# A decoder layer: the first norm, its modulation and the first two input products in another order

### What does this kernel compute?

```python
c_act = jax.nn.silu(c)
mod = (c_act @ w_ada[l] + b_ada[l])[:, None, :]
sh1, sc1, g1, sh2, sc2, g2 = jnp.split(mod, N_MOD, axis=-1)
h = rmsnorm(x, norm1_g[l]) * (1 + sc1) + sh1
z = h @ w_in                     # in mixer: six groups of columns
u, gb, gc, v, ga, gg = jnp.split(z, IN_SPLITS, axis=-1)
...
x = x + g1 * y
h = rmsnorm(x, norm2_g[l]) * (1 + sc2) + sh2
x = x + g2 * (jnp.square(jax.nn.relu(h @ w_ff1[l])) @ w_ff2[l])
```

### Which lines change?

- Loads: the weight of the first unit is issued before the second block of `w_ada` (it stood after it), and the second unit's weight before the third block (it stood after the fourth). The loads of the old states, which GpSimd issues, wait until the first block of `w_ada` has landed.
- The samples' rows of `x` are transposed with the small vectors, apart from the states; the states are transposed after the second column product.
- The root is taken in two parts, on columns 0 to 5 of the sums and on the rest, by ScalarE alone (scale and bias inside the root); the diagonals of the first six blocks are written in between.
- The norm is spread before the first column product. One row of `h` is finished (`h_pre`, `h_high`, `h_low`) before the next begins.
- The products of the first unit follow row by row, the tiles 0 and 1 ahead of tile 2; those of the second unit are put behind given rows. Columns are made two rows ahead, where it was three and more.

The core of the diff:

```diff
-COLS_AHEAD = 3
+SECOND_AT = {2: (0,), 3: (1,), 4: (2, 3), 5: (4,), 6: (5,), 7: (6, 7)}
...
             load_ada(0)
+            load_w(0)
             load_ada(1)
-            load_w(0)
-            load_ada(2)
-            load_ada(3)
             load_w(1)
-            for q in range(4, KD + ADA_SLOTS):
+            for q in range(2, KD + ADA_SLOTS):
                 load_ada(q)
...
+            pool.wait_ge(ada_loaded[0], 32)
             pool.dma_start(st_pool[:], state_pool.rearrange("l b t n -> (l b t) n")).then_inc(st_loaded, 16)
...
             pool.wait_ge(const_ready, made)
-            low(0, 0, 8)
             pool.wait_ge(rstd_ready, NT)
...
+            low(0, 0, 8)
             for k in range(KD):
-                if k == LAG:
-                    low(1, 1, 8)
                 pool.wait_ge(gains_ready, k + 1)
                 sample_h(A1, 0, k, k + 1)
+                if k == 1:
+                    low(1, 1, 8)
...
+            for i in range(3):
+                x_sum(i)
+            act.wait_ge(c_loaded, 32)
+            nc.scalar.activation(csig[:], crow[:], ACT.Sigmoid).then_inc(csig_ready, 1)
+            act.wait_ge(xs_loaded, 16)
+            row_sum(KD, slice(0, S), xsrow[:])
+            for i in range(3, 6):
+                x_sum(i)
+            row_root(slice(0, 6)).then_inc(first_root, 1)
+            x_sum(6)
+            x_sum(7)
+            row_root(slice(6, R)).then_inc(root_ready, 1)
+            for t in range(NT):
+                spread_copy(1, CHUNK_AT["norm1"], t)
             cols_to_rows(0)
+            act.wait_ge(tps_read, 4)
+            cols_bias(0)
             high_of(0)
-            spread_copy(1, CHUNK_AT["norm1"], 0)
-            act.wait_ge(tps_read, 3)
-            cols_bias(0)
-            spread_copy(1, CHUNK_AT["norm1"], 1)
-            spread_copy(1, CHUNK_AT["norm1"], 2)
+            h_high(0)
             cols_to_rows(1)
-            for k in range(KD):
+            copy_states(0)
+            for k in range(1, KD):
+                cols_bias(k)
+                if k == 1:
+                    copy_states(1)
+                h_high(k)
                 if k + 1 < KD:
-                    cols_bias(k + 1)
-                h_high(k)
-                if k + 2 < KD:
-                    cols_to_rows(k + 2)
+                    cols_to_rows(k + 1)
                 if k == 1:
                     high_of(1)
...
             for k in range(KD):
                 cols_gain(k)
-                if k == 0:
-                    dve.wait_ge(rstd_ready, NT)
                 h_pre(k)
-                if k:
-                    h_low(k - 1)
-            h_low(KD - 1)
+                h_low(k)
...
+                    for t in range(NT):
+                        spread(1, CHUNK_AT["norm1"], t)
                     pe.wait_ge(quarters_ready, 1)
-                    pe.wait_ge(tps_read, 3)
+                    pe.wait_ge(tps_read, 4)
                     modulate_cols(0)
-                    spread(1, CHUNK_AT["norm1"], 0)
                     transpose_cols(0)
-                    spread(1, CHUNK_AT["norm1"], 1)
-                    spread(1, CHUNK_AT["norm1"], 2)
                     modulate_cols(1)
+                    turn_states()
                     freed(n - 2)
-                    freed(n - 1)
-                    products_of_two(0, [chunk_of(n), chunk_of(n + 1)], COLS_AHEAD, cols_and_sample)
+                    for k in range(KD):
+                        if k + 1 < KD:
+                            transpose_cols(k + 1)
+                        cols_step(k, 0, chunk_of(n))
+                        if k + 2 < KD:
+                            modulate_cols(k + 2)
+                        for later in SECOND_AT.get(k, ()):
+                            if later == 0:
+                                freed(n - 1)
+                            cols_step(later, 1, chunk_of(n + 1))
```

More of the change, by code:

```diff
@@ L49, in plan @@
         chunk(("x", i), "V")
-    chunk("states", "V")
     chunk("norm1", "-")
+    chunk("states", "-")
     for c in range(CONV_C):
@@ L108 @@
 ADA_AFTER = {1: 4, 2: 4, 3: 3, 4: 3, 5: 2}
-COLS_AHEAD = 3
+SECOND_AT = {2: (0,), 3: (1,), 4: (2, 3), 5: (4,), 6: (5,), 7: (6, 7)}
 TAPS = {"ga": (19, 18, 9), "u": (4, 4), "v": (7, 7, 2), "gc": (5, 5, 2), "gb": (5, 5, CK + 1)}
-LAG = 2
 HT = 262
@@ L475, in decoder_trunk @@
         root_ready = sem("root_ready")
+        first_root = sem("first_root")
         diag_ready = sem("diag_ready")
@@ L833, in _ @@
                     const(nc.gpsimd.memset(head_rc[half, g // 2, t:t + 1], 1.0 / (t + 1)))
+            pool.wait_ge(const_ready, 4)
+            for g in range(4):
+                h = 64 * (g % 2)
+                pool.dma_start(pw[h:h + 64, g // 2, h:h + 64], pool_w[0, g]).then_inc(pw_loaded, 16)
+            pool.wait_ge(ada_loaded[0], 32)
             pool.dma_start(st_pool[:], state_pool.rearrange("l b t n -> (l b t) n")).then_inc(st_loaded, 16)
@@ L840, in _ @@
                 pool.dma_start(st_conf[:, i, :], conf_rows[i * 120:(i + 1) * 120, :]).then_inc(st_loaded, 16)
[L841 to L844, removed]
             def low(u, slot, n):
@@ L875, in _ @@
             pool.wait_ge(const_ready, made)
-            low(0, 0, 8)
             pool.wait_ge(rstd_ready, NT)
-            pool.wait_ge(freed_v, FREED_V[CHUNK_AT["states"]])
+            pool.wait_ge(tps_read, 4)
             link(nc.gpsimd.tensor_tensor(hs[:], xT[:, :, T:N], wk[0][:, T:N].unsqueeze(1).broadcast_to([P, KD, S]),
                                          ALU.mult))
+            low(0, 0, 8)
             for k in range(KD):
-                if k == LAG:
-                    low(1, 1, 8)
                 pool.wait_ge(gains_ready, k + 1)
                 sample_h(A1, 0, k, k + 1)
+                if k == 1:
+                    low(1, 1, 8)
             for u in range(2, U_FF - 2):
@@ L994, in _, with x_sum, row_root @@
             act.dma_start(xsrow[:], x_sample.rearrange("s a d -> (s a) d")).then_inc(xs_loaded, 16)
+            sums = 0
             def row_sum(i, rows, src):
-                if i:
-                    act.wait_ge(sumsq_ready, i)
-                nc.scalar.activation(wk[1][rows, 0:D], src, ACT.Square, accum_out=sumsq[rows, i:i + 1]
+                nonlocal sums
+                if sums:
+                    act.wait_ge(sumsq_ready, sums)
+                nc.scalar.activation(wk[2][rows, 0:D], src, ACT.Square, accum_out=sumsq[rows, i:i + 1]
                                      ).then_inc(sumsq_ready, 1)
[L1003 to L1007, removed]
+                sums += 1
+            def x_sum(i):
                 act.wait_ge(x_loaded[i], 16)
                 row_sum(i, slice(0, P), xrow[:, i, :])
-            act.wait_ge(xs_loaded, 16)
-            row_sum(KD, slice(0, S), xsrow[:])
+            def row_root(cols):
+                act.wait_ge(sumsq_ready, sums)
+                return nc.scalar.activation(rstd[:, cols], sumsq[:, cols], ACT.Sqrt, bias=eps[:], scale=1.0 / D)
             def high(u, slot, n, nth, prev_chunk):
@@ L1028, in root @@
             def root(n):
-                act.wait_ge(ms_ready, n)
+                act.wait_ge(ms_ready, n - 1)
                 nc.scalar.activation(rstd[:], rstd[:], ACT.Sqrt).then_inc(root_ready, 1)
@@ L1057, in cols_bias, with copy_states @@
                                          bias=b_adaT[:, j:j + 1]).then_inc(cols_biased, 1)
[L1059 to L1065, removed]
+            def copy_states(part):
+                m = CHUNK_AT["states"]
+                act.wait_ge(psum_full, m + 1)
+                if part == 0:
+                    nc.scalar.activation(dc[:, :, 0:256], chunk_of(m)[:, :, 0:256], ACT.Copy).then_inc(st_copied, 1)
+                else:
+                    nc.scalar.activation(dc[:, 0:POOL_C, 256:376], chunk_of(m)[:, 0:POOL_C, 256:376], ACT.Copy
+                                         ).then_inc(st_copied, 1)
@@ new lines, in _ @@
+            act.wait_ge(const_ready, 7)
+            for i in range(3):
[10 more added lines that the diff above has]
+            row_root(slice(6, R)).then_inc(root_ready, 1)
@@ L1463, in _, with copy_x @@
                                     ).then_inc(quarters_ready, 1)
-            for i in range(KD):
+            def copy_x(i):
                 n = CHUNK_AT[("x", i)]
-                if i == 4:
-                    dve.wait_ge(csig_ready, 1)
-                    nc.vector.tensor_tensor(csig[:], crow[:], csig[:], ALU.mult).then_inc(c_ready, 1)
                 dve.wait_ge(psum_full, n + 1)
@@ L1484, in mean_squares, with diagonal, sample_diagonal @@
                         ins.then_inc(ms_ready, 1)
+            def diagonal(dst, i0, i1):
+                nc.vector.tensor_tensor(dst[:, i0 * P:i1 * P].rearrange("p (i n) -> p i n", n=P),
+                                        ident[:].unsqueeze(1).broadcast_to([P, i1 - i0, P]),
+                                        rstd[:, i0:i1].unsqueeze(2).broadcast_to([P, i1 - i0, P]), ALU.mult
```

(88 more changed lines are left out.)

### What did one profiled run look like?

How to read it: one execution, slowest core, us unless ns; L and a number is a source line. 1 busy time by engine, 2 the same in 40 slices (tenths; PEclk the granted TensorE clock), 3 DMA queues, 4 the chain that set the end, 5 groups by cost and what they waited for, 6 DMA issues and landing times.

```text
span 1053.4 us, 19256 instructions
## 1 busy us (share of the span) xinstructions
PE 1026.3 (97%) x7811; PEld 996.0 (95%) x7811; DVE 826.8 (78%) x1188; ACT 436.2 (41%) x640; POOL 233.8 (22%) x248
## 2 busy tenths in 40 slices
PE   6999999999999999999999999999999999999997
PEld 5687899999999989999999999999999999999997
DVE  5677799984577977776777677699988988988865
ACT  6441222212355566555545555564343442432222
POOL 3720000000011400000000000045554554555500
PEclk8799999999999999999999999999999999999999
DMA  9979833442335642644444534487545445325213
GB/s 282 323 238 357 238 89 81 99 95 58 82 82 161 160 113 86 187 153 145 150 143 129 176 112 153 159 274 229 164 124 183 137 128 179 107 82 203 99 41 122
DMA packets 118258, 161.21 MB, mean 153 GB/s; under 512 B 6953, under 2 KB 80120, under 8 KB 116105
## 3 DMA queue, kind: packets, MB, share of 16 engines
q1 hardware_dynamic: 112279, 146.26, 43.1%
q0 software_dynamic: 5808, 13.17, 6.9%
q10 hardware_dynamic: 82, 0.55, 0.2%
HBM read 110.41 MB, written 37.44 MB: 140 GB/s over the span
## 4 chain that ended last, share of the span: by engine, by line
PE 83%; DVE 6%; DMA 4%; issue 2%; SPq 2%; ACT 1%; POOL 0%; POOLq 0%; DVEq 0%; ACTq 0%
PE banks L2503 27%; PE banks L2611 24%; PE banks L2245 22%; PE banks L2651 3%; PE banks L2265 2%; DMA plain<-in_w_ada 1%; SPq L626 1%; DMA plain<-in_w_ff 1%; PE banks L2393 1%; DVE split L2064 1%; DMA plain<-plain 1%; DMA plain<-in_w_in 1%; PE banks L2371 1%; PE banks L2680 0%; DVE xT L2108 0%
## 5 line engine op out<-in xcount | busy, mean ns | idle before, releaser
L2503 PE MATMUL banks<-split 128*128 128x262 f32 x2688 | 332.4, 286 | 4.9 <-DVE xT L1665 1.9
L2503 PEld LDWEIGHTS banks<-split 128*128 128x128 f32 x2688 | 330.0, 190 | 7.2 <-DVE xT L1665 2.1
L2611 PE MATMUL banks<-split 128*128 128x258 f32 x2352 | 283.3, 283 | 3.3 <-DVE xT L2108 1.6
L2611 PEld LDWEIGHTS banks<-split 128*128 128x128 f32 x2352 | 282.6, 189 | 3.9 <-issue 2.1
L2245 PEld LDWEIGHTS banks<-split 128*128 128x128 f32 x1629 | 256.9, 188 | 5.1 <-issue 3.4
L2245 PE MATMUL banks<-split 128*128 128x344 f32 x1629 | 260.8, 321 | 0.3 <-DMA split<-plain 0.3
L953 POOL TENSOR_TENSOR split<-plain,split 128x512 fp32r<-128x512 f32 x98 | 149.0, 1545 | 448.1 <-ACT split L1212 448.1
L1212 ACT ACTIVATE split<-plain 128x1024 fp32r<-128x1024 f32 x120 | 112.6, 949 | 178.7 <-PE banks L2611 138.3
L2111 DVE TENSOR_TENSOR xT<-xT,banks 128x516 f32<-128x516 f32 x180 | 123.1, 686 | 28.0 <-PE banks L2611 23.3
L1605 DVE SCALAR_TENSOR_TENSOR plain<-plain 128x1023 f32<-128x1023 f32 (+14 forms) x90 | 114.2, 1269 | 2.9
L2064 DVE TENSOR_TENSOR split<-plain,split 128x524 fp32r<-128x524 f32 x106 | 96.8, 918 | 2.1 <-ACT split L1305 1.9
(11 more groups left out here) (259 smaller groups left out, 812.1 us busy)
## 6 DMA issues: line engine op xcount, KB each, us to landing
plain<-hid_home SPq DMA_DIRECT2D x106, 262.0 KB, 3.5
hid_home<-xT SPq DMA_DIRECT2D x102, 262.0 KB, 3.5
plain<-in_w_ff SPq DMA_DIRECT2D x18, 1024.0 KB, 6.5
plain<-in_w_ada SPq DMA_DIRECT2D x16, 1024.0 KB, 7.9
plain<-in_w_ff SPq DMA_DIRECT2D x56, 256.0 KB, 3.8
plain<-in_w_in SPq DMA_DIRECT2D x17, 512.0 KB, 5.3
plain<-in_w_ada SPq DMA_DIRECT2D x16, 512.0 KB, 6.9
split<-plain POOLq DMA_DIRECT2D x15, 512.0 KB, 4.5
```

Source lines behind the costliest of these rows:

```text
L2503: last = nc.tensor.matmul(banks[:, bank + t, 0:width], weight(p, w, i), operand(p, x, pieces[n], t, width), start=(p in FIRST_OF_CHAIN and ...
L2611: last = nc.tensor.matmul(banks[:, bank + t, 0:QT], weight(p, h, 2 * kb + jj), halves(queue_piece(e, x))[:, t, 0:QT], start=(p in FIRST_OF ...
```

### What were the times without the change?

| what | value |
|---|---|
| time, median of 3 runs | 1053.43 us (1053.11 to 1055.74) |
| the profiled execution: its time, its span | 1055.32 us, 1053.4 us |
| TensorE busy | 1026.3 us (97%) |
| VectorE busy | 826.8 us (78%) |
| ScalarE busy | 436.2 us (41%) |
| GpSimd busy | 233.8 us (22%) |
| share of TensorE in the chain that ended last | 83% |
| bytes moved | 161.21 MB, mean 153 GB/s |
| granted TensorE clock in 25-30, 35-40 and 45-50 us | 0.50, 0.50, 1.00 |

### What did the forecast say?

TensorE was taken to wait for its feeds in the first 73 us. Rows end near 60.5, the pair near 64.7, the third unit starts near 69.9 instead of 73.21: 3.3 us gained, 1050.1 us (1046.3 to 1053.8).

### What happened to the run time?

The edit cost 1.5% of the run time.

The changed kernel takes 1069.28 us (median of four runs, 1068.35 to 1070.04), against 1053.27 us of the kernel before beside it: a ratio of 1.0146, with a 95% interval of 1.0128 to 1.0163. It is slower by 16.0 us. The profiled execution took 1068.35 us, its span is 1065.6 us (before: 1055.32 and 1053.4), so the two traces differ by 12.2 us.

What follows compares the result with a forecast made beforehand.

Steps and rivals of the forecast that it cites:

- The first row of h starts near 28 us: Start of the first two units: the first row of h begins near 28 us instead of 32.68.
- The start comes from waits taken out of the queue of loads: First 73 us: TensorE waits through the load queue; the first unit's weight, issued at 21.45 us, holds everything until 29.03.
- Each row is serial and takes 3.72 us: Rows of h: VectorE no longer prepares the next row meanwhile; about 4.0 us each with the gain, eight end near 60.5.
- the alternative: Slower case, 0.12: GpSimd's weight splitting holds rows over 5 us each from 31 us or later; pair ends near 75, kernel 1058.
- Some 25 products remain behind the last row, 4 us: End of the pair: some 25 products at 0.161 us each follow the last row, so it ends near 64.7 us.
- The third unit starts 8.1 us behind the first unit's end: Third unit: its weights split only after the first unit, ending 2.9 us before the pair; start 61.8 + 8.1 = 69.9 us.
- Later work moves as a whole: Behind the third unit's start: work is TensorE alone and moves up whole, a gain of about 3.3 us.

### Why was the prediction wrong?

The prediction was 1050.1 us, a gain of 3.3 us; the kernel got 16.0 us slower. The step that failed is the pace of the rows of `h`: a row was taken as its own three operations, about 4.0 us, so that eight rows would end at 60.5 us. The rows came every 5.9 us on average, and the last ended at 72.3 us.

The main cause is the new order of the rows of `h` and of the columns (shift and scale) that feed them. With the old order of both put back alone, the first two units (the pair) ended at 69.6 us instead of 76.3, the fourth unit started 7.0 us sooner, and the ratio to the kernel before fell from 1.0146 to 1.0092. The second cause is the wait of the third unit for a part of its weight: with one row of the second unit's products moved behind the first unit's end, the fourth unit started 4.9 us sooner. Both together gave back 11.2 of the 12.6 us that the trace shows at that point.

- *The first row of h starts near 28 us.* Right: 27.22 us. Which of the changes ahead of it (the weight's load, the samples apart, the early norm) brought it forward was not tested.
- *The start comes from waits taken out of the queue of loads.* Only in part. TensorE stood 3.10 us for the old states instead. With the states loaded first it stood 2.32 us for modulation weights, and the fourth unit started only 0.3 us sooner. Some 254 to 314 GB/s moved in each stretch from 20 to 45 us; between these two orders the choice was what was waited for.
- *Each row is serial and takes 3.72 us, about 4.0 with the gain (the small operation that makes a row's factor); eight rows end near 60.5 us.* This is the step that failed. (Eight rows of 4.0 from 28 make 60.0; the half microsecond changes nothing.) The three operations took what was read, but the sum left out what feeds a row. In the new order TensorE transposes the next row's shift and scale only in its turn between products, and ScalarE copies them only behind `h_high` of the row before, so the chain of a row holds parts of three engines' programs. From 41.86 to 44.97 us TensorE stood, with nothing to do until that copy came. At 45.84 us it had 18 products of the pair done, as in the kernel before at 45.63, and two of the eight column products fewer: the 4.3 us of early start were gone. From there to 70.6 us it did not stand, and the rows waited for its products.
- *What each order costs.* With the columns' order alone put back the pair ended 3.3 us sooner and the fourth unit started 2.7 us sooner; the ratio, 1.0137, cannot be told from the changed kernel's 1.0146. With VectorE's order put back as well the pair ended another 3.3 us sooner, of which 1.1 us were there before any stand of TensorE that VectorE's order caused. Some 1.3 us of these came at one gain of 128x9, which in VectorE's serial order took 2.39 us instead of 0.23 while GpSimd split a weight; with both orders put back, the split held another gain for 0.8 us. The Trainium skill, page "SBUF — State Buffer", section "Who interferes with whom", says of GpSimd and of VectorE in its two-port modes that who issues first holds their shared ports for the whole instruction and "the other **fully blocks**". The traces fit: the gain ended within 0.1 us of the split, 2.13 us long in the changed kernel and 2.39 us with the columns' order put back; whether the gain runs in such a mode, no run shows. The prediction named this hold-up, but for the alternative and not in the sum.
- *Some 25 products remain behind the last row, 4 us.* Right: 3.9 us, from 72.3 to 76.26.
- *The third unit starts 8.1 us behind the first unit's end.* Wrong: 11.5 us (73.47 to 85.00). The 8.1 us of before were taken as a constant, but they held a transfer of 4.9 us in which 0.7 MB moved in all, 0.5 of them its own. With the pair ending sooner behind the first unit (2.8 us, as the prediction had it, instead of 4.2), the refills of the modulation weights came 0.6 us behind the transfer's issue instead of 2.05, and it took 8.25 us.
- *Clock.* Not in the sum at all. TensorE's stands were followed by stretches at a granted clock of 0.50: nine products took 2.93 us there instead of 1.66. Behind the third unit's stand the clock was 0.66 on average over 5 us, and its 72 products took 13.15 us instead of 11.62.
- *Later work moves as a whole.* Right for the two traces: 12.6 us at the fourth unit, 12.2 us at the end. From one trace to another that later part differed by up to 8 us.

A way to a slower kernel was named: GpSimd's splitting takes the rows over 5 us each, at a stage begun no sooner than 31 us, and the pair ends near 75. The rows did take over 5 us and the pair ended at 76.26, but the stage began at 27.2 us, and in the changed kernel the splitting lengthened the one gain by only 1.9 us: that the ends agree is in part luck. Its price, 1058 us, was too low by its own sum (a pair's end at 75 puts the third unit at 80.2, 7.0 us late, and the kernel near 1060), and the longer wait of the third unit, which started at 85.00, was not in it.

What stays open: with both causes undone the fourth unit still starts 1.4 us late. The delay lies ahead of the pair, whose first product then starts at 40.12 us (38.34 before); TensorE there stands 1.24 us for the old states and transposes them later than the kernel before did, and whether that is the reason was not tested. That kernel's ratio, 1.0029, leaves some 3 us, and where the rest of them lies is not known.

### What carries over to other kernels?

An early start is worth nothing if the work behind it is then fed just in time: with the old order of rows and columns put back, the first product came at 39.5 us and the pair ended 6.7 us before that of the changed kernel, which began at 34.0, because what its rows needed was made further ahead. When a stage's order is changed, write down for each row what every engine's program puts between its inputs and its product, not only the length of the row's own operations. A lag that was read from the old trace (here 8.1 us) is a constant only if the transfers in it meet the same neighbours.

### What did the runs show that was not expected?

- With one row of the second unit's products moved, one 0.5 MB transfer was issued 0.6 us sooner and the refills behind it came 1.4 us further behind; it was waited for 4.9 us instead of 8.3. Over eight traces there was nothing in between: 4.89 to 4.92 us, or 7.95 to 8.29. Whether the refills or the next unit's transfer, which moved with them, made the difference is not told apart.
- The time of the same instructions differs from run to run. The first column product at 24 us took 1.07 us in the changed kernel (start 24.08), and 1.94 us in the run with the row of the second unit moved (start 24.22), where the program up to that point is the same. The granted clock in 25-30 us was 1.00 in the one and 0.50 in the other; just before, TensorE had not stood between the products that spread the norm in the one, and had stood 0.87 us in the other. The states' transposes began at 30.49 and 30.51 in both: the faster clock became a stand of 3.10 us, the slower one left 0.92 us.
